# Modulation panels spread from chunk 1 on, and a later split of the down panel in gated MLPs

### What does this kernel compute?

```python
def swiglu(h, w_gu, w_down):            # D_FF = 2816: ffn1, ffn2
    g, u = jnp.split(h @ w_gu, 2, axis=-1)
    return (jax.nn.silu(g) * u) @ w_down

def _sq_relu_mlp(h, w1, w2):            # D_FF_2 = 4096: mlp1 (768 tokens), mlp2 (512)
    return jnp.square(jax.nn.relu(h @ w1)) @ w2

mod = (c_act @ w_ada[l] + b_ada[l]).reshape(b, N_SUB, 3, D_MODEL)     # first block
mod_x = (jax.nn.silu(c) @ w_mod[l] + b_mod[l])[:, None, :]            # second block, each layer
mod_c = (jax.nn.silu(c_ctx) @ w_mod[l] + b_mod[l])[None, None, :]
```

### What was edited?

The first part sets other places for the modulation panels. In ffn2 the four of chunk 2 and the two of each of eight loop chunks (chunks 3 to 10) become two in each of chunks 1 to 10, all in the loop (five trips). In mlp1 the loop covers chunks 1 to 14 instead of 2 to 15, with two panels in each, and chunk 15 has none. The second part concerns both gated MLPs: ScalarE issues `split(p + 2)`, that of the down panel, at the start of half 1, before the wait for the second up product, where it was issued right after the wait for the first up product, ahead of half 0's function.

```diff
-            "ffn2": Mlp("ffn2", True, L, first["ffn2"], 36, ((0, 4), 2, 4)),
-            "mlp1": Mlp("mlp1", False, TT, first["mlp1"], 56, ((0,), 2, 7)),
+            "ffn2": Mlp("ffn2", True, L, first["ffn2"], 36, ((), 2, 5)),
+            "mlp1": Mlp("mlp1", False, TT, first["mlp1"], 56, ((), 2, 7)),
...
                 for n in range(2):
                     for v in (range(2, mods[1]) if n else range(min(2, mods[1]))):
                         mod_load(mods[0] + v, i, 2 * m.half)
-                    if n == 0:
-                        split(p + 1, i, m.per_trip)
+                    if m.gated or n == 0:
+                        split(p + n + 1, i, m.per_trip)
                     if m.gated or n == 1:
                         act.wait_ge(panel_used, lin(p + (n if m.gated else 0) + 1, m.per_trip, i))
-                        if n == 0:
-                            split(p + 2, i, m.per_trip)
                     else:
                         act.wait_ge(*at("up_first", ("start", st), lin(c + 1, 2, i)))
```

### What does the profiler show before the change?

One profiled execution on the slowest core, in us unless ns is written; L12 is line 12 of the kernel. 1 busy time (PEld: TensorE's weight loads), 2 busy tenths in 40 slices (PEclk: granted clock), 3 DMA queues, 4 the chain that ended last, 5 costly groups with the idle time before them and its releaser, 6 DMA issues.

```text
span 4225.2 us, 51378 instructions
## 1 busy us (share of the span) xinstructions
PE 3964.5 (94%) x19044; PEld 3202.4 (76%) x19044; DVE 2201.8 (52%) x3379; ACT 1367.3 (32%) x1834; POOL 1378.3 (33%) x1012
## 2 busy tenths in 40 slices
PE   7999898988997989999999899999898998999999
PEld 6888685877886848857888678888675856777887
DVE  4666746136775361357732357777645246724334
ACT  3222644242224252252132431111424242334223
POOL 2444341434552202102433222332130303553443
PEclk9999999999998999899999999999999999999999
DMA  4454221223441101101221123333120201232222
GB/s 189 175 180 177 80 93 48 90 80 140 150 154 71 60 1 58 38 1 40 69 72 70 50 90 119 119 112 117 40 67 13 83 1 60 90 103 77 99 95 84
DMA packets 57226, 364.77 MB, mean 86 GB/s; under 512 B 5744, under 2 KB 12144, under 8 KB 13936
## 3 DMA queue, kind: packets, MB, share of 16 engines
q1 hardware_dynamic: 42064, 271.11, 18.3%
q10 hardware_dynamic: 15008, 91.49, 5.7%
HBM read 360.49 MB, written 2.10 MB: 86 GB/s over the span
## 4 chain that ended last, share of the span: by engine, by line
issue 61%; POOL 22%; PE 16%; DVE 1%; POOLq 0%; DMA 0%; ACT 0%; DVEq 0%; ACTq 0%
POOL b_wlo L579 22%; PE ps L1750 5%; PE ps L1752 5%; PE ps L1751 5%; DVE b_macc L1201 1%; PE ps L1773 0%; POOLq L593 0%; DMA b_mraw<-mod_panels 0%; DVE b_y L1253 0%; DVE b_y L1306 0%; POOLq L595 0%; DVE b_x L1257 0%; DVE b_macc L1198 0%; PE ps L1835 0%; ACT b_whi L620 0%
## 5 line engine op out<-in xcount | busy, mean ns | idle before, releaser
L579 POOL TENSOR_TENSOR b_wlo<-b_raw,b_whi 128x512 fp32r<-128x512 f32 x1008 | 1378.1, 1399 | 2826.5 <-ACT b_whi L620 2826.5
L1750 PE MATMUL ps<-b_hhi,b_whi 128*128 128x512 f32 (+1 forms) x3000 | 1110.6, 370 | 26.5 <-POOL b_wlo L579 8.5
L1751 PE MATMUL ps<-b_hlo,b_whi 128*128 128x512 f32 (+1 forms) x3000 | 1100.4, 367 | 0.0
L1752 PE MATMUL ps<-b_hhi,b_wlo 128*128 128x512 f32 (+1 forms) x3000 | 1099.5, 366 | 0.0
L620 ACT ACTIVATE b_whi<-b_raw 128x2048 fp32r<-128x2048 f32 x252 | 481.5, 1911 | 935.4 <-PE ps L1752 911.5
L1750 PEld LDWEIGHTS ps<-b_hhi,b_whi 128*128 128x128 f32 x3000 | 568.7, 190 | 125.3 <-issue 23.5
L1752 PEld LDWEIGHTS ps<-b_hhi,b_wlo 128*128 128x128 f32 x3000 | 568.5, 190 | 93.3
L1751 PEld LDWEIGHTS ps<-b_hlo,b_whi 128*128 128x128 f32 x3000 | 568.7, 190 | 92.4 <-issue 1.9
L1201 DVE SCALAR_TENSOR_TENSOR b_macc<-b_mraw,b_csil,b_macc 128x256 f32<-128x256 f32 x868 | 500.0, 632 | 7.0
L1306 DVE TENSOR_TENSOR b_y<-ps,b_y 128x512 f32<-128x512 f32 x496 | 334.6, 689 | 247.5 <-PE ps L1752 247.4
L1750 PE MATMUL ps<-b_whi,b_dhi 128*128 128x512 f32 x992 | 399.0, 402 | 29.7 <-DVE b_y L1306 28.8
(11 more groups left out here) (298 smaller groups left out, 4935.0 us busy)
## 6 DMA issues: line engine op xcount, KB each, us to landing
b_raw<-panels SPq DMA_DIRECT2D x252, 1024.0 KB, 4.8
b_mraw<-mod_panels ACTq DMA_DIRECT2D x78, 1024.0 KB, 4.9
b_y<-mod_panels ACTq DMA_DIRECT2D x3, 1024.0 KB, 16.0
b_xin<-xT SPq DMA_DIRECT2D x1, 2048.0 KB, 25.8
b_mraw<-mod_panels SPq DMA_DIRECT2D x2, 1024.0 KB, 19.1
b_rope<-rope ACTq DMA_DIRECT2D x4, 512.0 KB, 3.7
outT<-b_xout SPq DMA_DIRECT2D x4, 512.0 KB, 3.6
b_mod<-mod_panels ACTq DMA_DIRECT2D x1, 1024.0 KB, 21.2
```

Source lines behind the costliest of these rows:

```text
L579: ins = pool.tensor_tensor(wlo[:, s, c], raw[:, s, c], whi[:, s, c].bitcast(F32), ALU.subtract)
L1750: pe.matmul(out, a[0], b[0], start=first, stop=False)
L1751: pe.matmul(out, a[0], b[1], start=False, stop=False)
L1752: return pe.matmul(out, a[1], b[0], start=False, stop=last)
```

### How long did it take before?

| | before |
|---|---|
| time, median of 3 runs | 4227.05 us (4225.01 to 4231.97) |
| the profiled execution's own time | 4227.05 us |
| its span in the trace | 4225.2 us |
| TensorE matmul busy | 3964.5 us, 94% |
| VectorE busy | 2201.8 us, 52% |
| GpSimd busy | 1378.3 us, 33% |
| ScalarE busy | 1367.3 us, 32% |

### What happened to the run time?

The kernel now needs 0.85% more time.

The changed kernel took 4264.11 us (median of 4 runs, 4257.38 to 4270.3) against 4229.24 us (4 runs) of the kernel before: a ratio of 1.0085, 95% interval 1.0073 to 1.0098: +36 us by the ratio, 35 us between the medians. The span of the profiled execution grew from 4225.2 to 4259.8 us, by 34.6 us.

What follows compares the result with a forecast made beforehand. TensorE was taken to bound the three MLP stages, waiting only for late operands from GpSimd or VectorE. The terms -13.4 + 11 + 8 + 7.5 + 5 gave +18 us, 4245 us, between 4229 and 4258.

Steps and rivals of the forecast that it cites:

- step 2: Ffn2's loop chunks: TensorE waits an estimated 1.2 us more for the low part in each of nine chunks, 11 us.
- step 6: Mlp1's chunk 1: two modulation panels make VectorE late to the first additions, about 5 us, by analogy.
- step 5: Ffn2's chunk 1: two modulation panels, loaded late, bring a late split of the same kind, another 7.5 us.
- step 4: Ffn1's first chunk: the copy ends only when the up products are over; split and low part cost about 8 us.
- Ffn1's loop has room for the late split: Ffn1's loop: the copy comes early, with some 1 us to spare, so no cost is counted.
- step 1: Ffn2's chunks 1 and 2: two modulation panels in each take about 69.7 us instead of 83.1, 13.4 us saved.
- The prediction's way to the other side: VectorE done in time in the loop, late first chunks partly absorbed: about 4218 us; chance of faster 0.09.

### Why was the prediction right in its direction and wrong in its size?

The measured outcome, +36 us by the ratio of 1.0085 (35 us between the medians), has one main cause: ScalarE splits the down panel only after it has waited for VectorE's product of half 0, so that GpSimd's low part comes after the up products and TensorE stands. With that split put right behind the Silu, and nothing else undone, the kernel took 4229.16 us instead of 4264.11; with the late split alone and all panels in their old places it took 4253.91 us, +0.59% on the kernel before. The new places of the modulation panels alone gave 4233.99 us, a ratio of 1.0005 (the kernel before beside these runs: 4233.84 us). The two parts do not simply add: on top of the late split the new places cost 10 us more.

The prediction named this mechanism and the direction, and said +18 us, 4245 us, at most 4258. In the traces the changed stretches grew by 33.2 us, where its sum gives 17 (the wait of ffn2's last chunk lies behind them). Of the 16 us between, 12 are in ffn2's loop (step 2), 4 in mlp1 (step 6) and 2.4 in ffn2's first loaded chunk (step 5); ffn1's (step 4) was priced 1.7 us too high. Step by step:

1. *Chunks 1 and 2 of ffn2, with two panels each instead of none and four, save 13.4 us.* Right: with the panels moved and the split left where it was, the stretch from chunk 2 to 3 took 34.87 us instead of 50.19, 15.3 us less, and two panels in a chunk of the loop cost 1.8 us (34.8 against 33.0), which leaves 13.5. In the changed kernel the stretch is 13.2 us shorter, as it has 2.1 us of the new wait in it.

2. *Each loop chunk of ffn2 waits 1.2 us for the low part, 11 us in nine chunks.* This is the step that failed most, and it failed in two terms. The raw sum from the rows was 1.8 us, and the wait in the trace is 1.80 to 1.82 us. The prediction then took 0.6 us off, as VectorE would finish its modulation work sooner with GpSimd idle. It did not: the last 14 instructions of that work took 5.62 us before and 5.62 us after. It was GpSimd that had been slowed where the two overlap (7.65 us for a low part before, 5.00 after). VectorE's and GpSimd's rows of the kernel before:

```profile
1215.82 5.62 DVE L1201 SCALAR_TENSOR_TENSOR b_macc<-b_mraw,b_csil,b_macc 128x256 f32<-128x256 f32 x14
1219.15 7.65 POOL L579 TENSOR_TENSOR b_wlo<-b_raw,b_whi 128x512 fp32r<-128x512 f32 x4 [7.23 <-ACT b_whi L620]
```

   And the cost of a wait is more than the wait. Two chunks after, from half 1 to half 1 (length; busy time of TensorE's matmuls, its weight loads, VectorE, ScalarE and GpSimd; the granted clock; the DMA share and GB/s), and the same of the kernel before:

```profile
1134.02:1172.38 38.36, 36.62 (x160) 29.92 (x160) 24.50 (x44) 7.98 (x7) 15.52 (x13) 0.96 0.36 137
1172.38:1209.36 36.98, 35.09 (x160) 28.80 (x160) 24.53 (x44) 7.98 (x7) 15.71 (x13) 1.00 0.38 142
```

```profile
1123.59:1158.31 34.72, 34.72 (x161) 28.80 (x160) 25.31 (x44) 7.99 (x8) 18.29 (x12) 1.00 0.39 150
1158.31:1193.18 34.87, 34.87 (x162) 28.89 (x161) 25.32 (x44) 7.99 (x7) 18.34 (x12) 1.00 0.40 151
```

   One chunk lost 2.1 us (36.98 - 34.87), the other 3.6 us (38.36 - 34.72), because after the wait the matmuls ran at half speed for a while. That came after three of the nine waits, those of chunks 5, 7 and 9. TensorE's timeline after one such wait:

```profile
1211.07 0.49 PE L1748 MATMUL ps<-b_whi,b_dhi 128*128 128x512 f32 x1 [1.82 <-POOL b_wlo L579]
...
1213.39 0.63 PE L1748 MATMUL ps<-b_whi,b_dhi 128*128 128x512 f32 x1
1213.82 0.63 PE L1749 MATMUL ps<-b_wlo,b_dhi 128*128 128x512 f32 x1
1214.24 0.63 PE L1750 MATMUL ps<-b_whi,b_dlo 128*128 128x512 f32 x1
...
1215.50 0.40 PE L1748 MATMUL ps<-b_whi,b_dhi 128*128 128x512 f32 x1
1215.74 0.40 PE L1749 MATMUL ps<-b_wlo,b_dhi 128*128 128x512 f32 x1
```

   From 1211.7 to 1214.7 the starts lie 0.43 us apart (the 1.2 GHz level), afterwards 0.23 (2.4 GHz). In all 21.5 us in eight of the nine chunks (2.1 us from chunk 2 to 3, 19.4 us from 3 to 10), where 1.2 us a chunk give 9.6. The Trainium skill, TensorE: Matmul & The Clock Gate, Part 1, says that TensorE has these two levels and falls to the lower one when idle; the trace agrees on the levels, and on the fall in three of nine waits of 1.8 us.

3. *Ffn1's loop has room for the late split.* Right: chunks 2 to 10 took 276.4 us before and 276.3 us after. VectorE's modulation work ahead of half 0 there is half of that in ffn2 (16 instructions, not 32), and TensorE has no wait for GpSimd there. The same late split is free in one MLP and costs 2 to 3.6 us a chunk in the other; what differs is what VectorE has in hand.

4. *Ffn1's first loaded chunk costs 8 us.* Nearly right, by another sum: 6.3 us (7.0 with the late split alone). TensorE's wait was only 3.25 us, since here VectorE did finish sooner: ScalarE's copy ended 18.1 us behind the start of chunk 0's last Silu (84.75 to 102.82), instead of 21.7 us (84.30 to 105.97). The rest goes with the clock, 0.88 of full speed in the 29.33 us around the wait, where the kernel before has 1.00. ScalarE's and TensorE's rows after:

```profile
102.19 0.63 ACT L715 ACTIVATE b_dhi<-b_tmp 128x512 fp32r<-128x512 f32 x1 [5.96 <-DVE b_tmp L1287]
```

```profile
109.74 0.79 PE L1748 MATMUL ps<-b_whi,b_dhi 128*128 128x512 f32 x1 [3.25 <-POOL b_wlo L579]
```

5. *Ffn2's first loaded chunk costs 7.5 us, because of the split.* Too small. It cost 11.7 us, 9.9 without the 1.8 us for two panels that step 1 counts. The way was as forecast: the copy came late, and TensorE waited 8.37 us. ScalarE's and TensorE's rows after:

```profile
979.31 1.89 ACT L620 ACTIVATE b_whi<-b_raw 128x2048 fp32r<-128x2048 f32 x1
```

```profile
986.79 0.79 PE L1748 MATMUL ps<-b_whi,b_dhi 128*128 128x512 f32 x1 [8.37 <-POOL b_wlo L579]
```

   But the split is not what it hangs on: with the panels moved and the split left where it was, 9.5 of the 11.7 us stayed. Then GpSimd's low part, 5.04 us for a panel in ffn2's loop of the kernel before, took 13.75 us while VectorE multiplied the two modulation panels, and came 5.13 us late. What both cases share is two panels in this chunk, whose work VectorE began only at 963.4 us in the changed kernel, after a wait of 3.95 us for the load.

6. *Mlp1's first loaded chunk costs 5 us.* Right in kind, 9.0 us in size, and also there with the panels moved and the split as before (8.7 us). ScalarE's and TensorE's rows after:

```profile
2512.30 0.84 ACT L715 ACTIVATE b_dhi<-b_tmp 128x768 fp32r<-128x768 f32 x1 [15.16 <-DVE b_tmp L1290]
```

```profile
2517.52 0.80 PE L1748 MATMUL ps<-b_whi,b_dhi 128*128 128x512 f32 x1 [8.77 <-DVE b_y L1304]
```

   VectorE takes 14.3 us for two panels (2497.1 to 2511.4), after a wait of 4.97 us for their load; the additions come late, and TensorE waits 8.77 us, where its longest such wait was 2.25 us before. The granted clock is 0.84 in the 29.66 us from 2513.05 on.

The prediction's way to the other side, 4218 us with VectorE in time and the first chunks absorbed, did not come, but its gain is there once the late split and mlp1's part are left out: with only ffn2's panels moved the kernel took 4221.62 us, a ratio of 0.9969.

### What carries over to other kernels?

Before work is moved behind a wait on an in-order queue, read what that wait ends on in each stage that runs the code: the same two lines were free where VectorE had little to do, and cost 18 us in the trace where it was behind. Price a wait of the bound engine at more than its length, as its clock may fall after it. And price extra work on a second engine apart in the first chunk of a stage, where its loads have just been issued: two panels put there cost 9 us in either MLP, and 1.8 us in a chunk of ffn2's loop.

### What did the runs show of the hardware?

- After nearly equal waits of TensorE (1.80 to 1.82 us) the clock fell after some and not after others. In ffn2 of the changed kernel it fell in chunks 5, 7 and 9 (38.36 to 38.38 us) and not in chunks 2, 3, 4, 6 and 8 (36.84 to 36.99 us). What decides it was not tried.
- VectorE and GpSimd slow each other, and which of them yields changes. Ahead of half 0, 14 VectorE instructions (two inputs in SBUF, 128x256) took 9.79 us beside a GpSimd low part of 5.59 us, and the next 14 took 5.62 us with GpSimd idle. VectorE's and GpSimd's rows of a loop chunk of ffn2 in the changed kernel:

```profile
1186.92 9.79 DVE L1199 SCALAR_TENSOR_TENSOR b_macc<-b_mraw,b_csil,b_macc 128x256 f32<-128x256 f32 x14
1187.67 5.59 POOL L579 TENSOR_TENSOR b_wlo<-b_raw,b_whi 128x512 fp32r<-128x512 f32 x4 [6.38 <-ACT b_whi L620]
...
1197.16 5.62 DVE L1199 SCALAR_TENSOR_TENSOR b_macc<-b_mraw,b_csil,b_macc 128x256 f32<-128x256 f32 x14
```

  In ffn2's first loaded chunk, with the panels moved and the split left where it was, it was the reverse: VectorE's 14 took 5.63 us and GpSimd's four instructions 13.75 instead of 5.04 us. One of the four alone took 9.62 us (from 966.18), and 21 modulation instructions of VectorE that began after it each took their usual 0.34 to 0.48 us. Shortest, median and longest of GpSimd's 1008 in that run, in ns:

```profile
L579 POOL TENSOR_TENSOR b_wlo<-b_raw,b_whi x1008: 1255/1295/9623, 13.3 to 4199.7; 128x512 fp32r<-128x512 f32 x168
```

  The Trainium skill, SBUF — State Buffer, section "Who interferes with whom", says of the port pair that the two share that it is an exclusive lock, and that whoever issues first has it for the whole instruction. The trace agrees in that a GpSimd instruction is held up rather than all four slowed evenly. It does not agree in the order: VectorE's 21 began after that one and ran ahead of it. Why VectorE went first here and the two took turns in the loop (GpSimd's four instructions of 1.3 to 1.5 us between VectorE's of 1.5 us) is open.
